# Row and column tiles in attention, no GpSimd low parts, a reordered router and constant matmuls in a two-layer decoder trunk

## The chip, the cores and the metric

The kernel runs on one core of one Trainium2 chip. The metric is the time of one execution on the device in microseconds (us), the median over runs. Times inside an execution come from one profiled execution and count from the start of its span. The engines are TensorE (PE in the rows), VectorE (DVE), ScalarE (ACT), GpSimd (POOL) and SyncE (SP); SyncE and ScalarE issue transfers.

## What is computed

Two layers of a decoder trunk on 256 rows of 1024 numbers, and a last RMSNorm. The reference, cut to what matters here:

```python
h = rmsnorm(x, norm1);  proj = h @ w_in            # q, k, v | u, g | merge logits
q, k = apply_rope(q), apply_rope(k)                # 3 groups x 8 heads x 64
for gi, (window, dilation) in enumerate(((128, 1), (512, 4), (2048, 16))):
    o, lse = dilated_window_attention(q[gi], k[gi], v[gi], window, dilation)
attn = sum over groups of softmax(lse) * o         # 8 heads x 64
rec = rg_lru(causal_conv(u));  lru_out = gelu(g) * rec
mixed = gate0 * (attn @ w_proj_attn) + gate1 * (lru_out @ w_proj_lru)
x = x + mixed @ w_out
h2 = rmsnorm(x, norm2)
g_idx = argmax(h2 @ wg + bg);  top 2 of the 4 experts of that group
x = x + sum over the chosen experts of w * (silu(h2 @ w_gate) * (h2 @ w_up)) @ w_down
```

Everything is float32.

## The kernel before, in words

Each engine has its own instruction queue, written out by hand, and they meet through semaphores; one loop runs over the two layers. Rows are held as two tiles of 128, so 256 rows are NT = 2 tiles.

At the top of a layer ScalarE sums squares, GpSimd raises to the power -1/2, VectorE normalises (`xn`, L741) and TensorE transposes `xn` in 16 pieces (L1205). The projections then go in 44 units of weights, 128x2048 each (1 MB), in the order u, q, k, v, g, merge, LRU projection (pl), attention projection (pa) and output (wo). SyncE fetches them into a ring of three slots. Each is split in two parts whose sum is the float32 number: ScalarE copies it to the rounded type fp32r (`high`, L346), and the rest is a subtraction (`low`), whose columns 0 to 1279 go to VectorE (L657) and 1280 to 2047 to GpSimd (L591). TensorE makes three products of each weight tile, high x high, high x low and low x high (`feat_unit` L1097 to L1099, `tok_unit` L1082 to L1084). An activation is split in the same way.

Attention of head h goes between units 22 + 2h and 24 + 2h. Scores: six products for three groups (L1227 for the second row tile with 256 keys, L1230 for the first with 128), all with the 64 rows of the array in which this head's q and k lie. VectorE scales, masks and takes the maximum, ScalarE the exponential; after the next unit TensorE transposes the nine blocks of probabilities (L1289), ScalarE copies them to `pT`, and after the second unit nine products with v follow, the transposed probabilities stationary and 64 columns of v moving (L1301, L1305). VectorE divides by the sum (L856) into `attn`, which TensorE transposes after the last head (L1313); ScalarE and VectorE split it (L519, L907) for the pa units.

The boundary to the experts: VectorE adds the output projection to x (L937), ScalarE sums squares, GpSimd adds the two halves and raises to the power (L619, L598, L601), TensorE transposes x (L1144), ScalarE copies it, and TensorE forms 20 router logits per row (L1325, small weights `cur`). VectorE scales x to `h2` (L947), and picks groups and experts in a chain of small operations in which each waits for the one before (L953 to L996: `lg`, `goh`, `sel`). Five products with a triangle (`tri`) and ones give each row its rank in its expert (L1332 to L1336); VectorE turns ranks into selection matrices (L664). Ahead of them in TensorE's queue stand four products that clear the sums (`zero_sums`, L1130).

Experts go in eight pairs per layer, in a loop: a gather by products with the selection matrices (L1120, 32 matmuls of 128x128 with 128 moving columns), gate, up and down products in two column halves of the array (L1158), a scatter (L1109, L1110). Their weights come through a ring of 12 MB that reuses buffers of the first stage.

At the start SyncE issues x, then the constants (small weights, identity, triangle, rank numbers, cos, sin, masks), then the weights. The last RMSNorm (L1060) waits for a row of norm weights that ScalarE issues behind the last sums of squares.

## Time and profile before

| | us |
|---|---|
| median of three runs | 1190.8 (1188.64 to 1191.29) |
| profiled execution | 1190.31 |
| its span | 1188.4 |

| engine | busy us | share of the span | instructions |
|---|---|---|---|
| TensorE | 1113.6 | 94% | 6530 |
| VectorE | 508.4 | 43% | 727 |
| ScalarE | 394.3 | 33% | 512 |
| GpSimd | 265.7 | 22% | 123 |

TensorE's mean granted clock is 0.963 of full speed. Busy time is an average over stages: TensorE is the engine to look at, and where it waits another engine's line decides. Of GpSimd's 265.7 us 243.1 are the low parts of the weights.

### The profile page before, as it was taken

The numbers are of one execution on the slowest core, as the hardware profiler recorded it, in microseconds if no ns is written. First come the engines' busy times: TensorE is split into PE (matmuls) and PEld (weight loads), VectorE is DVE, ScalarE is ACT, GpSimd is POOL, SyncE is SP. The second block draws the span as 40 slices with busy tenths as digits, with TensorE's granted clock in tenths as the row PEclk, the third lists the DMA queues.
The fourth block names the chain that finished last, engine by engine and source line by source line (L and its number), as shares of the span: only waits on it lengthen the run. The fifth ranks groups of instructions, "written<-read, shape, count | busy, mean of one in ns | idle before, by whom it ended". The sixth has DMA issues, their size and how long they took to land.

```text
span 1188.4 us, 17579 instructions
## 1 busy us (share of the span) xinstructions
PE 1113.6 (94%) x6530; PEld 807.0 (68%) x6530; DVE 508.4 (43%) x727; ACT 394.3 (33%) x512; POOL 265.7 (22%) x123
## 2 busy tenths in 40 slices
PE   5998999999879999999799979999999799999995
PEld 5886799999764444444388868999988644444442
DVE  6859537644641111111287784384445411111112
ACT  4574445444320111111255634455533211111111
POOL 4344352244320000000043424324342200000000
PEclk9999999999978999999989989999989699999998
DMA  8433543435556999999644445423363489999993
GB/s 317 164 120 142 182 173 107 143 143 201 207 213 271 411 421 422 421 422 421 285 178 177 143 143 176 142 107 138 112 268 148 204 356 424 422 421 423 421 421 132
DMA packets 42551, 301.32 MB, mean 254 GB/s; under 512 B 4720, under 2 KB 5360, under 8 KB 6256
## 3 DMA queue, kind: packets, MB, share of 16 engines
q1 hardware_dynamic: 41760, 296.72, 63.2%
q10 hardware_dynamic: 720, 3.67, 0.8%
q8 instruction: 42, 0.69, 0.2%
q14 instruction: 29, 0.24, 0.1%
HBM read 299.32 MB, written 1.05 MB: 253 GB/s over the span
## 4 chain that ended last, share of the span: by engine, by line
PE 63%; issue 20%; POOL 10%; DVE 5%; ACT 1%; DMA 1%; DVEq 0%; POOLq 0%; ACTq 0%
PE pS L1158 29%; POOL low L591 10%; PE pair L1097 3%; PE pS L1120 3%; PE pair L1099 3%; PE pair L1098 3%; PE pO L1120 3%; PE pair L1082 3%; PE pair L1084 3%; PE pair L1083 3%; PE pair L1109 2%; PE pair L1110 1%; PE pS L1227 1%; PE pO L1301 1%; DVE low L657 1%
## 5 line engine op out<-in xcount | busy, mean ns | idle before, releaser
L591 POOL TENSOR_TENSOR low<-raws,high 128x768 fp32r<-128x768 f32 x88 | 243.1, 2769 | 387.9 <-ACT high L346 387.9
L657 DVE TENSOR_TENSOR low<-raws,high 128x1280 fp32r<-128x1280 f32 x88 | 143.6, 1633 | 131.3 <-ACT high L346 131.1
L346 ACT ACTIVATE high<-raws 128x2048 fp32r<-128x2048 f32 x88 | 168.5, 1919 | 41.0 <-PE pair L1099 26.6
L1158 PE MATMUL pS<-wide,s 128*64 128x512 f32 x768 | 171.0, 594 | 0.0
L1097 PE MATMUL pair<-act_h,high 128*128 128x256 f32 x512 | 148.9, 291 | 2.9 <-POOL low L591 2.3
L1082 PE MATMUL pair<-high,act_h 128*128 128x512 f32 x352 | 142.5, 405 | 5.7 <-DVE act_l L923 3.5
L1099 PE MATMUL pair<-act_h,low 128*128 128x256 f32 x512 | 146.4, 286 | 0.0
L1098 PE MATMUL pair<-act_l,high 128*128 128x256 f32 x512 | 146.3, 286 | 0.0
L1083 PE MATMUL pair<-low,act_h 128*128 128x512 f32 x352 | 138.5, 393 | 0.0
L1084 PE MATMUL pair<-high,act_l 128*128 128x512 f32 x352 | 138.5, 393 | 0.0
L1158 PEld LDWEIGHTS pS<-wide,s 128*64 128x64 f32 x768 | 53.8, 137 | 101.6 <-issue 100.4
L1158 PE MATMUL pS<-raws,s 128*64 128x512 f32 x384 | 119.0, 611 | 0.0
L598 POOL TENSOR_SCALAR rstd<-ss 128x1 f32<-128x1 f32 x10 | 4.2, 423 | 495.5 <-ACT s L351 494.6
L1097 PEld LDWEIGHTS pair<-act_h,high 128*128 128x128 f32 x512 | 99.8, 195 | 5.1 <-DVE act_l L752 3.7
L1098 PEld LDWEIGHTS pair<-act_l,high 128*128 128x128 f32 x512 | 99.8, 195 | 0.0
L1099 PEld LDWEIGHTS pair<-act_h,low 128*128 128x128 f32 x512 | 99.7, 195 | 0.0
L1158 PEld LDWEIGHTS pS<-raws,s 128*64 128x64 f32 x384 | 35.1, 141 | 71.1 <-issue 70.9
L1082 PEld LDWEIGHTS pair<-high,act_h 128*128 128x128 f32 x352 | 67.0, 190 | 20.2 <-issue 4.6
L1084 PEld LDWEIGHTS pair<-high,act_l 128*128 128x128 f32 x352 | 66.9, 190 | 14.6
L1083 PEld LDWEIGHTS pair<-low,act_h 128*128 128x128 f32 x352 | 67.1, 191 | 13.1
L710 DVE SCALAR_TENSOR_TENSOR lru_l<-pS,ws,lru_h 128x512 fp32r<-128x512 f32 x32 | 24.0, 750 | 101.3 <-ACT lru_h L379 101.3
L691 DVE SCALAR_TENSOR_TENSOR s<-s,pS 128x512 f32<-128x512 f32 x16 | 11.0, 687 | 121.8 <-ACT s L369 121.8
(217 smaller groups left out, 1805.3 us busy)
## 6 DMA issues: line engine op xcount, KB each, us to landing
raws<-stream SPq DMA_DIRECT2D x136, 1024.0 KB, 4.9
wide<-stream SPq DMA_DIRECT2D x96, 1024.0 KB, 14.3
v<-stream SPq DMA_DIRECT2D x16, 1024.0 KB, 15.3
at<-stream SPq DMA_DIRECT2D x16, 1024.0 KB, 13.1
s<-stream SPq DMA_DIRECT2D x16, 1024.0 KB, 15.0
at<-blockdiag ACTq DMA_DIRECT2D x2, 1024.0 KB, 5.2
v<-norm_rows ACTq DMA_DIRECT2D x3, 512.0 KB, 7.5
xs<-x_in SPq DMA_DIRECT2D x1, 1024.0 KB, 4.9
```

The source lines that it names most:

```text
L346: nc.scalar.activation(high[:, s, :], raws[:, s, :], ACT.Copy).then_inc(high_ready, 1)
L591: nc.gpsimd.tensor_tensor(low[:, s, POOL_AT:UCOL], raws[:, s, POOL_AT:UCOL], high[:, s, POOL_AT:UCOL].bitcast(f32), ALU.subtract).then_inc ...
L657: nc.vector.tensor_tensor(low[:, s, 0:POOL_AT], raws[:, s, 0:POOL_AT], high[:, s, 0:POOL_AT].bitcast(f32), ALU.subtract).then_inc(low_dve, 1)
L710: nc.vector.scalar_tensor_tensor(y_l[:, cols], bank[1 + half], ws[:, 0:1], y_h[:, cols].bitcast(f32), ALU.mult, ALU.subtract).then_inc([fl ...
L1082: mm(outs[t], xh(k0 + k, t), high[:, slot, w], start=start and k == 0, stop=False)
L1083: mm(outs[t], xh(k0 + k, t), low[:, slot, w], start=False, stop=False)
L1084: ins = mm(outs[t], xl(k0 + k, t), high[:, slot, w], start=False, stop=stop and k == 3)
L1097: mm(o, high[:, slot, w], xh[:, k, :], start=k == 0, stop=False)
L1098: mm(o, high[:, slot, w], xl[:, k, :], start=False, stop=False)
L1099: ins = mm(o, low[:, slot, w], xh[:, k, :], start=False, stop=k == ktiles - 1)
L1120: ins = mm(bank[2 + half][:, (c % 4) * P:(c % 4 + 1) * P], part[:, t, c * P:(c + 1) * P], pe_01[:, t, :], start=n == 0, stop=n == 3)
L1158: ins = mm(out[rows, :], x[:, k0 + k, rows], ring[2 * j + a][:, k * 512:(k + 1) * 512], start=start and k == 0, stop=stop and k == 3)
```

## The change

- Scores: the weight columns of q and k of group 2 are swapped in pairs beforehand, so that group 2 of a head lies in the other 64 rows of the array than groups 0 and 1. The six products alternate between the two, and each group's scores have a bank of PSUM of their own.
- Products with v: v is stationary, `pT` moves, and two heads are done together in two column halves, after every second head (`PV_STEPS`). The result is already transposed; `attn` and its transposes fall away. The division by the sum moves to VectorE ahead of the transposes of the probabilities, which move to the middle of the second unit.
- VectorE makes the whole low part of a weight, and the low part of `h2`; GpSimd keeps only the power.
- Boundary: x of tile 0 is transposed inside the last unit, its logits follow at once; only half of tile 1 remains behind the unit. `h2` is made without the reciprocal root, which ScalarE and VectorE apply when they split it. Two small operations of the selection move behind it, one falls away, and three products instead of five stand ahead of the ranks.
- Constant matmuls: 32 products of ones with ones (`keep_warm`), at the top of each layer and between the logits and `zero_sums`. Nothing reads them.
- Start and end: x comes in two transfers, the constants are issued by ScalarE, and the last row of norm weights is issued in the loop behind each layer's experts.

```diff
+PV_STEPS = {2 * ATT0 + 4 * c + 4: c for c in range(HEADS // 2)}
...
+            eng.dma_start(smalls[:, :, :], small).then_inc(const_in, 16)
+            eng.dma_start(ident[:, :], tables[:, 0:128]).then_inc(const_in, 16)
+            eng.dma_start(v[:, 0, 0:P], tables[:, 128:256]).then_inc(const_in, 16)
+            eng.dma_start(s2[:, 0:768], masks).then_inc(mask_in, 16)
...
+                            eng.wait_ge(pv_done, l * 4 + c + 1)
+                            nc.scalar.activation(aT_h[:, c, :], pO[:, 0:S], ACT.Copy).then_inc(aT_high, 1)
...
+                    eng.wait_ge(rstd_ready, l * 4 + t + 3)
                     eng.wait_ge(h2_ready, l * 2 + t + 1)
-                    nc.scalar.activation(h2_h[:, t, :], h2[:, t, :], ACT.Copy).then_inc(h2_high, 1)
+                    nc.scalar.activation(h2_h[:, t, :], h2[:, t, :], ACT.Copy, scale=rstd[:, t:t + 1]
+                                         ).then_inc(h2_high, 1)
...
+                load_row(LAYERS)
...
-                nc.gpsimd.tensor_tensor(low[:, s, POOL_AT:UCOL], raws[:, s, POOL_AT:UCOL],
-                                        high[:, s, POOL_AT:UCOL].bitcast(f32), ALU.subtract
-                                        ).then_inc(low_pool, 1)
...
-                nc.vector.tensor_tensor(low[:, s, 0:POOL_AT], raws[:, s, 0:POOL_AT],
-                                        high[:, s, 0:POOL_AT].bitcast(f32), ALU.subtract
-                                        ).then_inc(low_dve, 1)
+                nc.vector.tensor_tensor(low[:, s, :], raws[:, s, :], high[:, s, :].bitcast(f32), ALU.subtract
+                                        ).then_inc(low_ready, 1)
...
+                                nc.vector.tensor_scalar(pr, pr, rden[:, t:t + 1], None, ALU.mult
+                                                        ).then_inc(scaled, 1)
...
+                                if t == 0:
+                                    eng.wait_ge(wo_tile0, l + 1)
+                                else:
+                                    eng.wait_ge(w_used, done)
...
+                def low_h2(t, half):
+
+                    cols = slice(512 * half, 512 * half + 512)
+                    eng.wait_ge(h2_high, l * 2 + t + 1)
+                    nc.vector.scalar_tensor_tensor(h2_l[:, t, cols], h2[:, t, cols], rstd[:, t:t + 1],
+                                                   h2_h[:, t, cols].bitcast(f32), ALU.mult, ALU.subtract
+                                                   ).then_inc(h2_low, 1)
...
+                low_h2(1, 0)
...
-                chain.link(nc.vector.tensor_scalar(rank[:, :, 0:NE], rank[:, :, 0:NE], -1.0, None, ALU.add))
                 slots_of(main, 0)
-                chain.link(nc.vector.tensor_reduce(over[:, :], pO[:, 128:128 + NE], AX.X, ALU.max))
+                low_h2(0, 1)
+                low_h2(1, 1)
...
+            def transpose_tile(l, t):
+
+                eng.wait_ge(x_mixed, l * 3 + t + 2)
+                for c in range(4):
+                    ins = nc.tensor.transpose(bank[t][:, c * P:(c + 1) * P], xs[:, t, (4 + c) * P:(5 + c) * P],
+                                              ident[:, :])
+                ins.then_inc(x2T_done, 1)
+
+            def keep_warm(count):
+
+                for _ in range(count):
+                    mm(bank[1][:, 0:P], ones[:, :], ones[:, :], start=True, stop=True)
...
+                keep_warm(WARM)
...
-                        for g in range(GROUPS):
+                        for t, g in ((1, 0), (1, 2), (1, 1), (0, 2), (0, 0), (0, 1)):
                             c = 4 * g + head // 2
-                            mm(pS[:, g * S:(g + 1) * S], qT[hp, c, P:S], kT[hp, c, :], start=True, stop=True)
-                        for g in range(GROUPS):
-                            c = 4 * g + head // 2
-                            ins = mm(pS[:, 768 + g * P:768 + (g + 1) * P], qT[hp, c, 0:P], kT[hp, c, 0:P],
+                            row = ((head + g // 2) % 2) * HD
+                            hp = slice(row, row + HD)
+                            col, w = (g * 512, S) if t else (g * 512 + S, P)
+                            ins = mm(pS[:, col:col + w], qT[hp, c, t * P:(t + 1) * P], kT[hp, c, 0:w],
                                      start=True, stop=True)
                         ins.then_inc(qk_done, 1)
...
+                                           wo_tile0 if end else None,
+                                           (lambda: transpose_tile(l, 0)) if end else None)
...
+                            for kb in range(2):
+                                for g in range(GROUPS):
+                                    for a in range(2):
+                                        h = 2 * c + a
+                                        ins = mm(pO[a * HD:(a + 1) * HD, kb * P:S],
+                                                 v[:, kb, g * 512 + h * HD:g * 512 + (h + 1) * HD],
+                                                 pT[:, a, (3 * g + 2 * kb) * P:(3 * g + 2 + kb) * P],
+                                                 start=kb == 0 and g == 0, stop=kb == 1 and g == GROUPS - 1)
...
-                for half in range(2):
-                    if half:
-                        transpose_x(l, 1, l * 3 + 2, pS)
-                    eng.wait_ge(x2T_ready, l * 4 + 2 * half + 2)
-                    for t in range(NT):
-                        for k in range(4 * half, 4 * half + 4):
-                            ins = mm(logits[t], x2T[:, k, t * P:(t + 1) * P],
-                                     cur[:, C_RW + 20 * k:C_RW + 20 * (k + 1)], start=k == 0, stop=k == KD - 1)
-                ins.then_inc(logits_done, 1)
-
+
+                def route(t, ks):
+                    for k in ks:
+                        ins = mm(logits[t], x2T[:, k, t * P:(t + 1) * P],
+                                 cur[:, C_RW + 20 * k:C_RW + 20 * (k + 1)], start=k == 0, stop=k == KD - 1)
+                    return ins
+
+                eng.wait_ge(x2T_ready, l * 4 + 3)
+                route(0, range(KD)).then_inc(logits_done, 1)
+                route(1, range(4))
+                transpose_tile(l, 1)
+                eng.wait_ge(x2T_ready, l * 4 + 4)
+                route(1, range(4, KD)).then_inc(logits_done, 1)
+                keep_warm(WARM)
...
-                mm(pO[:, 128:144], ones[:, :], sel[:, 0, :], start=True, stop=False)
-                mm(pO[:, 128:144], ones[:, :], sel[:, 1, :], start=False, stop=True).then_inc(rank_done, 1)
-                eng.wait_ge(h2_low, l * 2 + 2)
+                mm(pO[:, 80:96], tri[:, :], sel[:, 1, :], start=False, stop=True).then_inc(rank_done, 1)
+                mm(pS[:, 0:NE], ones[:, :], sel[:, 0, :], start=True, stop=False)
+                mm(pS[:, 0:NE], ones[:, :], sel[:, 1, :], start=False, stop=True).then_inc(total_done, 1)
...
+            if kind in "qk" and c % A == 1024:
+                w = w.reshape(D, HEADS // 2, 2, HD)[:, :, ::-1].reshape(D, 512)
```

TensorE's queue from the end of head 1's second unit to head 2's scores, before (`at` holds `pT`, `raws` holds q and k, `pO` and `pS` are PSUM):

```order
L1097 MATMUL pair<-act_h,high 128x256
L1098 MATMUL pair<-act_l,high 128x256
L1099 MATMUL pair<-act_h,low 128x256
L1301 MATMUL pO<-v,at 128x64 [waits attn_ready,pT_ready]
L1301 MATMUL pO<-v,at 128x64 x5
L1305 MATMUL pO<-v,at 128x64 x3
L1215 REGISTER_ALU
L1227 MATMUL pS<-raws 128x256 [waits pT_ready,pair_read1]
L1227 MATMUL pS<-raws 128x256 x2
L1230 MATMUL pS<-raws 128x128 x3
```

and after, at the same place, the end of the second unit first:

```order
L1107 MATMUL pair<-act_h,high 128x256
L1108 MATMUL pair<-act_l,high 128x256
L1109 MATMUL pair<-act_h,low 128x256
L1334 MATMUL pO<-at,v 64x256 [waits pair_read1,pair_read0,pT_ready]
L1334 MATMUL pO<-at,v 64x256 x5
L1334 MATMUL pO<-at,v 64x128 x6
L1240 REGISTER_ALU
L1254 MATMUL pS<-raws 128x256 [waits pT_ready,pair_read1]
L1254 MATMUL pS<-raws 128x256 x2
L1254 MATMUL pS<-raws 128x128 x3
```

Nine products of 64 columns per head became twelve of 256 and 128 columns for heads 0 and 1 together; before head 1's scores none stand any more.

TensorE's queue behind the last output unit, before (`xs` is x, `cur` the router's weights):

```order
L1144 MATMUL pS<-ident,xs 128x128 [waits x_mixed]
L1144 MATMUL pS<-ident,xs 128x128 x3
L1142 REGISTER_ALU
L1144 MATMUL pS<-ident,xs 128x128 [waits x_mixed]
L1144 MATMUL pS<-ident,xs 128x128 x3
L1322 REGISTER_ALU
L1325 MATMUL pO<-cur,s 128x20 [waits x2T_ready]
L1325 MATMUL pO<-cur,s 128x20 x3
L1325 MATMUL pS<-cur,s 128x20 x4
L1130 MATMUL pair<-lru_h,att_h 128x512 [waits m_y_zero]
L1130 MATMUL pair<-lru_h,att_h 128x512 x3
L1332 MATMUL pO<-sel,tri 128x16 [waits sel_ready]
```

and after (`pS<-ones` are the constant matmuls):

```order
L1344 MATMUL pO<-cur,s 128x20 [waits x2T_ready,rw_ready]
L1344 MATMUL pO<-cur,s 128x20 x7
L1344 MATMUL pS<-cur,s 128x20 x4
L1163 REGISTER_ALU
L1165 MATMUL pS<-ident,xs 128x128 [waits x_mixed]
L1165 MATMUL pS<-ident,xs 128x128 x3
L1344 MATMUL pS<-cur,s 128x20 [waits x2T_ready]
L1344 MATMUL pS<-cur,s 128x20 x3
L1172 MATMUL pS<-ones 128x128 x32
L1140 MATMUL pair<-lru_h,att_h 128x512 [waits m_y_zero]
L1140 MATMUL pair<-lru_h,att_h 128x512 x3
L1358 MATMUL pO<-sel,tri 128x16 [waits sel_ready]
```

The first rows after are all of tile 0 and the half of tile 1 that was there; four transposes and four products remain, and then the constant matmuls stand ahead of the zero sums and of `sel`.

TensorE's queue at the top of the program, before:

```order
L1200 UNCONDITIONAL_BRANCH [waits table_zero,const_in]
L1200 ISA
L1205 MATMUL pair<-ident,s 128x128 [waits xn_ready]
L1205 MATMUL pair<-ident,s 128x128 x7
L1202 REGISTER_ALU
L1205 MATMUL pair<-ident,s 128x128 [waits xn_ready]
```

and after:

```order
L1224 UNCONDITIONAL_BRANCH [waits table_zero,const_in]
L1172 MATMUL pS<-ones 128x128 x32
L1227 ISA
L1230 MATMUL pair<-ident,s 128x128 [waits xn_ready]
L1230 MATMUL pair<-ident,s 128x128 x7
L1227 REGISTER_ALU
```

The constant matmuls stand between the wait for the constants and the wait for `xn`.

## Rows read from the trace of the kernel before

**Rows 1.** Timeline of TensorE, end of head 0: start, busy us, instruction, [idle before <-releaser].
```profile
177.01 1.45 PE L1301 MATMUL pO<-v,at 128*128 128x64 f32 x12
...
179.06 1.56 PE L1227 MATMUL pS<-raws 64*128 64x256 f32 x6
180.46 0.83 PE L1230 MATMUL pS<-raws 64*128 64x128 f32 x6
181.21 0.39 PE L1097 MATMUL pair<-act_h,high 128*128 128x256 f32 x1
```

**Rows 2.** Timeline of TensorE, end of attention in layer 1.
```profile
297.32 1.09 PE L1313 MATMUL pS<-ident,at 128*128 128x128 f32 x8 [0.64 <-DVE at L856]
300.08 0.36 PE L1097 MATMUL pair<-att_h,high 128*128 128x256 f32 x1 [1.67 <-DVE att_l L907]
```

**Rows 3.** Timeline of TensorE, rotated k in layer 1.
```profile
120.75 0.47 PE L1280 MATMUL pO<-ident,v 128*128 128x128 f32 x1 [6.35 <-DVE v L820]
```

**Rows 4.** Groups of TensorE's instructions: busy us, mean ns | idle before, releasers.
```profile
L1082 PE MATMUL pair<-high,act_h 128*128 128x512 f32 x352 | 142.5, 405 | 5.7 <-DVE act_l L923 3.5 <-DVE low L657 2.2
```

**Rows 5.** Timeline of TensorE, boundary of layer 1.
```profile
336.60 0.96 PE L1325 MATMUL pO<-cur,s 128*128 128x20 f32 x8
...
342.18 2.06 PE L1130 MATMUL pair<-lru_h,att_h 128*128 128x512 f32 x4
```

**Rows 6.** Chain that ended last, boundary of layer 1: start, us, what.
```profile
342.78 0.23 DVE lg L953
...
345.22 2.20 DVE goh L974
...
349.49 0.20 DVE sel L996
...
352.00 3.68 PE pS L1120 x16
...
359.09 5.33 PE pS L1158 x16
```

**Rows 7.** Windows: us, busy us of each engine (instructions), PEclk, DMA share, GB/s.
```profile
336.80:341.90 5.10, 4.14 (x37) 3.91 (x37) 2.89 (x4) 3.43 (x7) 2.67 (x6) 1.00 0.75 276
352.00:359.10 7.10, 7.10 (x34) 6.98 (x36) 1.21 (x9) 0.60 (x1) 0.00 (x0) 0.50 0.00 0
433.80:437.90 4.10, 4.10 (x39) 4.03 (x38) 0.69 (x1) 1.08 (x2) 0.00 (x0) 1.00 1.01 422
596.40:604.90 8.50, 7.93 (x36) 7.53 (x37) 5.91 (x10) 6.06 (x10) 1.15 (x1) 0.50 0.65 246
884.80:891.60 6.80, 5.91 (x28) 5.94 (x29) 2.24 (x3) 1.71 (x1) 3.13 (x1) 0.50 0.54 196
```

**Rows 8.** Timeline of TensorE, tops of layer 1 and layer 2.
```profile
16.76 0.38 PE L1097 MATMUL pair<-act_h,high 128*128 128x256 f32 x1 [2.30 <-POOL low L591]
...
596.41 3.67 PE L1205 MATMUL pair<-ident,s 128*128 128x128 f32 x16 [7.69 <-issue]
```

**Rows 9.** Timeline of VectorE, end of the program.
```profile
1182.75 2.48 DVE L1060 SCALAR_TENSOR_TENSOR s<-xs,rstd,v 128x1024 f32<-128x1024 f32 x2 [4.56 <-DMA v<-norm_rows]
```

**Rows 10.** Timeline of TensorE, expert products in two column halves.
```profile
388.81 3.60 PE L1158 MATMUL pS<-raws,s 128*64 128x512 f32 x16
```

**Rows 11.** Timeline of VectorE, before the wait of rows 3.
```profile
91.38 1.48 DVE L657 TENSOR_TENSOR low<-raws,high 128x1280 fp32r<-128x1280 f32 x1
92.78 2.28 DVE L831 TENSOR_TENSOR s<-s 128x2048 f32<-128x2048 f32 x1
95.10 3.81 DVE L832 SCALAR_TENSOR_TENSOR s<-s 128x2048 f32<-128x2048 f32 x1
...
101.61 0.69 DVE L820 TENSOR_TENSOR v<-v 128x512 f32<-128x512 f32 x1
...
103.59 2.03 DVE L820 TENSOR_TENSOR v<-v 128x512 f32<-128x512 f32 x1
```

**Rows 12.** DMA issues on the page: KB each, median us from issue to landing.
```profile
v<-norm_rows ACTq DMA_DIRECT2D x3, 512.0 KB, 7.5
```

More of the change, by code:

```diff
@@ L153, in build @@
         ws = sb("ws", [P, 1])
+        warm = sb("warm", [P, 1])
+        four = iota[:, 2 * CAP:2 * CAP + EG]
         xn = s0[:, 0:2048].rearrange("p (t d) -> p t d", t=NT)
@@ L607, in _ @@
                     settled(eng)
-                    power(t, l * 6 + t + 2)
-                for u in range(SLOTS):
-                    split_w(l, u)
+                    power(t, l * 4 + t + 2)
                 eng.wait_ge(xT_done, l * 4 + 4)
@@ L638, in _ @@
                 eng.wait_ge(ss_ready, LAYERS * 2 + t + 1)
-                power(t, LAYERS * 6 + t + 2)
+                power(t, LAYERS * 4 + t + 2)
         @block.vector
@@ new lines, in _ @@
+                        if kind == "wo" and i == 22:
+                            for t in range(NT):
+                                if t == 0:
+                                    eng.wait_ge(wo_tile0, l + 1)
+                                else:
+                                    eng.wait_ge(w_used, done)
+                                nc.vector.tensor_tensor(xs[:, t, 512:D], xs[:, t, 512:D],
+                                                        pair[b][:, t * 512:(t + 1) * 512], ALU.add
+                                                        ).then_inc(x_mixed, 1)
+                                eng.wait_ge(x_mixed, l * 3 + t + 2)
+                                nc.vector.tensor_tensor(h2[:, t, 512:D], xs[:, t, 512:D], nrow[:, 512:D], ALU.mult
+                                                        ).then_inc(h2_ready, 1)
@@ L950, in _ @@
-                eng.wait_ge(logits_done, l + 1)
-                for t in range(NT):
                     ps = logits[t]
@@ L1073, in unit_there, with tok_unit @@
             def unit_there(count):
-                eng.wait_ge(low_dve, count + SLOTS)
-                eng.wait_ge(low_pool, count + SLOTS)
-            def tok_unit(slot, xh, xl, outs, k0, start, stop):
+                eng.wait_ge(low_ready, count + SLOTS)
+            def tok_unit(slot, xh, xl, outs, k0, start, stop, tile0=None, between=None):
                 for t in range(len(outs)):
                     for k in range(4):
+                        if between is not None and t == 1 and k == 2:
+                            between()
                         w = slice(k * 512, (k + 1) * 512)
@@ L1084, in tok_unit, with feat_unit @@
                         ins = mm(outs[t], xl(k0 + k, t), high[:, slot, w], start=False, stop=stop and k == 3)
+                    if tile0 is not None and t == 0:
+                        ins.then_inc(tile0, 1)
                 return ins
-            def feat_unit(slot, xh, xl, out, ktiles, first_of=None):
+            def feat_unit(slot, xh, xl, out, ktiles, first_of=None, between=None):
                 width = UCOL // ktiles
                 for f in range(width // P):
+                    if f and between is not None:
+                        between()
                     o = out[:, f * S:(f + 1) * S]
@@ L1236, in _, with transpose_probs @@
                         last = n == GROUP_UNITS[i] - 1
+                        def transpose_probs():
+                            eng.wait_ge(scaled, l * 16 + 2 * head + 2)
+                            for blk in range(9):
+                                g, part = (blk // 2, 1 + blk % 2) if blk < 6 else (blk - 6, 0)
+                                ins = nc.tensor.transpose(pS[:, (3 * g + part) * P:(3 * g + part + 1) * P],
+                                                          probs[:, blk * P:(blk + 1) * P], ident[:, :])
+                            ins.then_inc(pT_done, 1)
+                        mid = transpose_probs if 0 <= head < HEADS and n == 1 else None
                         if kind in ("u", "g", "m"):
-                            ins = feat_unit(u % SLOTS, hT_h, hT_l, outs[n], KD, l if u == 0 else None)
+                            ins = feat_unit(u % SLOTS, hT_h, hT_l, outs[n], KD, l if u == 0 else None, mid)
                         elif kind in ("q", "k", "v"):
@@ L1255, in _ @@
                         if p == W_UNITS - 1:
-                            transpose_x(l, 0, l * 3 + 1, pair[1])
+                            transpose_x(l)
                         if 5 <= p <= 8:
@@ L1392 @@
         for kind, c in zip(GROUP_KINDS, cols):
-            (k_units if kind in "qkv" else f_units)(row, w_in[l][:, c:c + 512])
+            w = w_in[l][:, c:c + 512]
+            if kind in "qk" and c % A == 1024:
+                w = w.reshape(D, HEADS // 2, 2, HD)[:, :, ::-1].reshape(D, 512)
+            (k_units if kind in "qkv" else f_units)(row, w)
             row += 2
```

270 lines of the change are left out of this document (114 added, 156 removed).

## The prediction

> **What bounds the kernel now.** I read the page first, whose busy shares stand in the table above, then TensorE's timeline stretch by stretch, then the windows with the granted clock, and last the timeline of VectorE where TensorE waits for it. TensorE is busy nearly throughout, so time can be won only where its work gets shorter, or in the few holes that it has. In the projection stage it runs without a hole from unit to unit; what stands between the units is the attention. Head 0 shows it: the products with v run from 177.01 to 179.06 and the next head's scores from 179.06 to 181.21, when the next unit starts [rows 1]. That is 2.05 + 2.15 us for each of 16 heads. The holes are these: at the end of attention TensorE waits 0.64 us for the scaling and 1.67 us for the low part of the attention output [rows 2]; for the rotated k it waits 6.35 us, once in a layer [rows 3]; units of wide products wait 5.7 us in the whole run, 3.5 of it for the low part of the mixed rows and 2.2 for the low part of a weight [rows 4]. The largest hole is the boundary to the experts: the last unit's products end where the router's begin, at 336.60, the gather begins at 352.00, and between them stand logits, a chain of small VectorE operations and the selection [rows 5, 6]. There the clock counts too: the first gather ran wholly at a granted clock of 0.50 (1.2 GHz), while the same gather of a later pair ran at 1.00 (2.4 GHz) [rows 7]. The expert pairs themselves are dense and the change leaves them alone. At the top of layer 2 TensorE starts only at 596.41, after 7.69 us in which it waited for nothing that the profile shows [rows 8]. At the end the last scaling waits 4.56 us for a row of norm weights [rows 9].
>
> **The change part by part.** All sums are made against the profiled execution, 1190.3 us, which is 0.5 us under the median of the runs.
>
> *Scores.* The same six products per head are issued, but group 2 lies in the other 64 rows of the array and alternates with groups 0 and 1. If two row halves work side by side, the half with two groups sets the time: two thirds of 2.15 is 1.43 us, and I take 1.5, since the order ends with two products in one half. That is -0.65 x 16 = **-10.4** (bounds: 0 and -11.5). No row shows two row halves at once. The nearest is the expert products, two column halves that alternate: 16 passes of 512 columns in 3.60 us, 0.225 each [rows 10], while a pass of 256 columns in the scores takes (180.46 - 179.06) / 6 = 0.233 alone. So halves do overlap there, almost fully.
>
> *Products with v.* Now v is the stationary operand and two heads fill the two column halves: per head three products over 256 query columns and three over 128. By the scores' rows these cost 0.467 and (181.21 - 180.46) / 3 = 0.25 us, so 2.15 us per head. Side by side a pair of heads takes 2.15 in place of 4.10: -1.95 x 8 = **-15.6**; one after the other 4.30, which is +1.6 in all. I take the first, as it is just the form of [rows 10]. The scaling of the probabilities moves ahead of their transposes. It is hidden, since these now stand half a unit (some 2.9 us) later. Without that cover two operations over 1152 columns, about 1.5 us by the 0.69 us for 512 columns in [rows 11], would show in every head.
>
> *End of attention.* The transposes of the output fall away with their waits. From the end of the products with v (297.32 - 0.64) to the first dependent unit pass 3.4 us [rows 2]. A copy and a subtraction of 256 columns remain, each under the 0.69 us of [rows 11], with hand-overs 1.2 us: -2.2 per layer. In layer 2 this hole also dropped the clock: 884.8 to 891.6 ran at 0.50 with 5.91 us of work [rows 7], which is worth 2.6 us and should go with the hole. Together **-7.0** (bounds -3 and -7.5).
>
> *No GpSimd low parts.* VectorE's share of a split grows from 1280 to 2048 columns: from 1.48 us to the 2.28 us that a like operation on 128x2048 took, +0.8. Against it stands what GpSimd cost it: the next operation of that size took 3.81 us and another 12 us later as much, and an addition took 2.03 us that elsewhere takes 0.69 [rows 11]. In the chain of VectorE that ends the rotary wait there are five splits (+4.0) and some 4.9 us of such stretching, so the wait shrinks by 0.9: **-2** for two layers (bounds +8 if nothing comes back, -10 if the splits cost nothing). The 5.7 us of [rows 4] sit behind VectorE work that is stretched in the same way; I take **-3.5** (bounds 0, -5.7).
>
> *Boundary.* Before, two additions, eight transposes, two copies and both halves of the logits lie between 336.60 and 342.18. Now tile 0 goes through inside the last unit, and one addition, four transposes, one copy and four products are left: about half, so the logits end near 339.5. From the first logit to the selection VectorE took 6.9 us, 2.2 of it one 128x8 comparison [rows 6] that, beside neighbours of 0.2 us, was only held up; so the selection stands at about 345. On TensorE 32 constant matmuls and then the zero sums are queued ahead of the products of the selection, and these of everything in the expert stage. The constant matmuls have the form of the gather (128x128, 128 columns). They start near 339.5, and before the change the clock still stood at 1.00 from 336.8 to 341.9, through the sparse work of the router [rows 7]. The 16 later gathers, each some 4.1 us of nothing else on TensorE, ran at 1.00 throughout, as the one in [rows 7]. So I take the clock as held: 32 matmuls take 4.2 us, the zero sums half of 2.06, and TensorE is there at 344.7, as the selection comes. From selection to gather passed 2.3 us at half clock with five products; with three, one VectorE operation fewer and full clock 1.4. The gather begins at about 346.5 in place of 352.0 (-5.5), takes 4.2 in place of 7.1 and the first expert products 3.6 in place of 5.33 (-4.6): **-20** for two layers. Bounds: if the clock has fallen before the constant matmuls start they take 7.1 us, the zero sums 2.06, and the gather begins at 350.3: -3.4 in all; at best -22.
>
> *Layer tops.* The same 32 matmuls stand ahead of the transposes. In layer 2 TensorE is the late one, and cold: 596.4 to 604.9 at 0.50 [rows 7]. They cost 7.0 us, of which some 1.6 come back, as the first unit, from about 600.6 on, ran at half clock there and will start later: +5.4. In layer 1 they wait for the constants, whose issue moves from SyncE's queue to ScalarE's, beside x and three weight units. A transfer of 512 KB on that queue took 7.5 us [rows 12]; at this pace 0.98 MB takes 14 us, so the matmuls start at some 15. At best they start some 2 us ahead of where the transposes did before (16.76 - 2.30 - 3.67 = 10.8 [rows 8]), when these had the constants and waited for x. With 7.0 for the matmuls, 3.67 for the transposes and half a microsecond of hand-over the first unit starts between 20 and 26 in place of 16.76; +3 and +9 are the bounds and I take +6. Together **+11.4**.
>
> *End.* The last row of norm weights is fetched in the loop, not after it. Of 4.56 us some 1.1 remain for the last tile's sum of squares and power: **-3.4** (bounds 0, -4.6).
>
> Sum: -10.4 - 15.6 - 7.0 - 2 - 3.5 - 20 + 11.4 - 3.4 = -50.5, so **1140 us**.
>
> The Trainium skill, TensorEngine Tiling (Array Packing), Key Properties, says that a change of tiling mode, though not of the tile, drains TensorE, and that tiles work independently. By it the alternation inside a head would be free; the 0.225 us of [rows 10] agree for columns, and no row shows it for rows.
>
> **The rivals.** *A, the clock falls first.* In the hole of 7.69 us ahead of 596.41 it had fallen, as the transposes behind it ran at half pace at once (3.67 us for 16 [rows 8]); between 336.6 and 339.5 the router's sparse work leaves it 2.9 us to fall. Then the constant matmuls run at 0.50 and nothing is held: +16.6, 1156 us; for one layer alone 1148. For it: the first gather, 7.1 us of nothing but such matmuls, did not raise the clock [rows 7]. Against it: before the change it had not fallen 5 us after the last dense unit there.
>
> *B, the tiles do not overlap.* Scores 0 and products +1.6: 1140 + 27.6 = 1167; if only the row halves fail, 1150. Against the second: [rows 10].
>
> *C, the constant matmuls raise the clock at the layer tops.* Then half of them and the 16 transposes (3.67 us [rows 8]) run at full clock, and the first unit too: about 9 us less, 1131. The Trainium skill, TensorE: Matmul & The Clock Gate, Part 1, says that sustained activity releases the throttle, which would bring this about. The first gather of [rows 7] speaks against it, 7.1 us at 0.50.
>
> *D, slower.* TensorE drains at each change of half. There are four changes in a head's scores and eleven in a pair's products: 64 + 88 = 152. On top of B it decides from (1190.3 + 2.4 - 1167) / 152 = 0.17 us each. The tail of a pass in [rows 1] (1.56 - 1.40 = 0.16) paid once gives 1191, paid twice, with a weight load behind it, 1215. Against it: [rows 10] alternates at every pass.
>
> **How the numbers follow.** My forecast has 0.50 (its own range 1133 to 1148), A 0.25, B 0.13, C 0.07, D 0.05. The range 1130 to 1161 holds the forecast, A, C and the row half of B, and leaves out the rest of B and D. 0.2% (2.4 us) is about what a measurement of this kernel can tell from no change. Faster has all but D and the bad end of B together with late constants: 0.94; same 0.02; slower 0.04.
>
> **What would show it.** Between two units at an even head only about 1.5 us of scores, at an odd one 2.15 + 1.5; the last pair's output to the first dependent unit 1.2 us; no fall of the clock near 342 and a gather at about 346.5 that takes 4.2 us; the first transposes at 596.4 + 7.0 relative to the layer's start; scaling at the end right behind the power. The prediction is wrong if the constant matmuls at the boundary run at 0.22 us each, if the scores still take 2.15, or if VectorE's larger splits open waits at units that had none.

## The result and the profile after

The changed kernel takes 1163.8 us (median of four, 1162.63 to 1165.76) against 1191.05 for the kernel before beside it: a ratio of 0.9765, interval 0.9750 to 0.9781. It is faster, as forecast, but by 27 us and not by 50; the time lies above the range of 1130 to 1161. In the profiled executions the span went from 1188.4 to 1161.0 us.

Marks on TensorE's timeline of both kernels, each the start of the named work, show where it went. Two values are layer 1 and layer 2; a wide unit is one whose products move 512 columns, the first unit's move 256.

| stretch | before | after | difference | forecast |
|---|---|---|---|---|
| start to first unit, layer 1 | 16.76 | 29.11 | +12.35 | +6 |
| first unit to first wide unit, both layers | 25.85, 26.27 | 23.32, 23.33 | -5.5 | see text |
| first wide unit to first scores | 119.64, 120.96 | 116.96, 115.53 | -8.1 | see text |
| first scores to attention projection | 137.83, 137.82 | 123.76, 123.76 | -28.1 | -30.4 |
| attention projection to logits | 36.52, 39.14 | 36.82, 35.35 | -3.5 | see text |
| logits to gather | 15.40, 15.41 | 14.38, 15.87 | -0.6 | -11 |
| gather to the first unit of layer 2 | 248.64 | 256.04 | +7.4 | +0.8 |
| gather of layer 2 to the end | 248.16 | 246.77 | -1.4 | -8 |

The forecast for the three stretches marked "see text" was -8.1 in all (splits, waits, clock at the end of attention); they gave -17.1, of which 3.8 are the first units at full clock (1.8 and 2.0, see the run without constant matmuls); of that the forecast booked 1.6, with the top of layer 2. The last two stretches hold the experts (forecast -4.6 in each layer), the top of layer 2 (+5.4) and the end (-3.4).

**Attention.** TensorE's timeline after, behind head 1: start, busy us, instruction.

```profile
197.76 2.17 PE L1334 MATMUL pO<-at,v 128*64 128x256 f32 x24
199.86 1.57 PE L1254 MATMUL pS<-raws 64*128 64x256 f32 x12
201.36 0.38 PE L1107 MATMUL pair<-act_h,high 128*128 128x256 f32 x1
```

Against [rows 1]: a pair's products with v take 199.86 - 197.76 = 2.10 us in place of 4.10 (forecast 2.15), a head's scores 1.50 in place of 2.15 (forecast 1.5).

**Splits.** VectorE's timeline after at the place of [rows 11], then TensorE's at the place of [rows 3].

```profile
101.35 2.28 DVE L646 TENSOR_TENSOR low<-raws,high 128x2048 fp32r<-128x2048 f32 x1
...
105.87 2.29 DVE L820 SCALAR_TENSOR_TENSOR s<-s 128x2048 f32<-128x2048 f32 x1
...
127.77 0.48 PE L1317 MATMUL pO<-ident,v 128*128 128x128 f32 x1 [3.28 <-DVE v L808]
```

The operation that took 3.81 us before takes 2.29; a split takes 2.28, as priced. The wait for the rotated k is 3.28 us in place of 6.35. One of 0.82 us stands two units earlier, where 0.62 stood before. Of the wide units' 5.7 us of waits [rows 4] 0.7 are left, as the row of their group after shows:

```profile
L1088 PE MATMUL pair<-high,act_h 128*128 128x512 f32 x352 | 141.3, 401 | 0.7 <-DVE act_l L906 0.7
```

**Layer tops.** TensorE's timeline after, first of layer 1, then of layer 2 (compare [rows 8]).

```profile
18.05 7.06 PE L1172 MATMUL pS<-ones 128*128 128x128 f32 x32 [18.05 <-DVE mask L711]
24.92 3.63 PE L1230 MATMUL pair<-ident,s 128*128 128x128 f32 x16
29.11 0.39 PE L1107 MATMUL pair<-act_h,high 128*128 128x256 f32 x1 [0.56 <-DVE act_l L734]
...
589.33 7.06 PE L1172 MATMUL pS<-ones 128*128 128x128 f32 x32 [7.68 <-issue]
596.20 3.04 PE L1230 MATMUL pair<-ident,s 128*128 128x128 f32 x16
600.39 0.39 PE L1107 MATMUL pair<-act_h,high 128*128 128x256 f32 x1 [1.15 <-DVE act_l L734]
```

The constant matmuls take 7.06 us in each layer, as priced for half clock. Windows of the top of layer 2 (us, busy us of each engine, granted clock, DMA share, GB/s):

```profile
589.40:596.10 6.70, 6.70 (x32) 6.70 (x32) 2.24 (x2) 0.00 (x0) 0.00 (x0) 0.50 0.46 159
...
598.50:599.20 0.70, 0.70 (x7) 0.50 (x5) 0.00 (x0) 0.61 (x2) 0.00 (x0) 1.00 0.00 0
```

The clock stayed at 0.50 through the constant matmuls and reached 1.00 in the transposes behind them. (In layer 1 the windows read 1.00 over the same matmuls, but the pace is the same 0.22 us each, so there the pace decides.) In layer 1 they start only at 18.05, behind VectorE's wait for the constants (VectorE's timeline after):

```profile
17.02 0.23 DVE L709 CAST tri<-v 128x128 fp32r<-128x128 f32 x1 [15.10 <-DMA sin<-tables]
```

**Boundary.** TensorE's timeline after, from the end of the last output unit to the gather (compare [rows 5]).

```profile
329.97 1.86 PE L1344 MATMUL pO<-cur,s 128*128 128x20 f32 x16
331.67 1.05 PE L1344 MATMUL pS<-cur,s 128*128 128x20 f32 x8
332.57 0.64 PE L1165 MATMUL pS<-ident,xs 128*128 128x128 f32 x4
333.99 1.07 PE L1344 MATMUL pS<-cur,s 128*128 128x20 f32 x8 [0.79 <-DVE s L947]
334.90 6.38 PE L1172 MATMUL pS<-ones 128*128 128x128 f32 x32
341.08 2.02 PE L1140 MATMUL pair<-lru_h,att_h 128*128 128x512 f32 x4
342.90 0.21 PE L1358 MATMUL pO<-sel,tri 128*128 128x16 f32 x1
...
344.35 0.47 PE L1130 MATMUL pS<-att_h,act_h 128*128 128x128 f32 x1 [0.39 <-DVE att_h L652]
```

VectorE's timeline after, the end of the selection, and windows after (us, busy us of each engine, granted clock, DMA share, GB/s).

```profile
338.87 0.19 DVE L992 TENSOR_TENSOR sel<-goh,oh_sum 128x32 fp32r<-128x32 f32 x1
```

```profile
333.80:335.60 1.80, 1.61 (x14) 1.61 (x15) 1.43 (x6) 0.15 (x1) 0.00 (x0) 1.00 0.98 405
...
336.20:341.00 4.80, 4.80 (x24) 4.80 (x24) 3.10 (x21) 0.77 (x5) 0.00 (x0) 0.50 1.01 425
344.30:351.40 7.10, 7.05 (x34) 6.93 (x34) 2.58 (x11) 0.60 (x1) 0.00 (x0) 0.50 0.02 6
...
902.30:904.10 1.80, 1.72 (x8) 1.72 (x9) 0.96 (x4) 0.04 (x1) 0.00 (x0) 0.50 1.02 428
```

The selection is ready at 339.06, nine microseconds behind the unit's end where it took thirteen before (349.69 - 336.60 [rows 5, 6]). But TensorE takes it only at 342.90: the constant matmuls and the zero sums are in front of it. The clock was at 1.00 when the constant matmuls began at 334.90 and fell under them, so they ran mostly at half pace, and the gather took 7.1 us at 0.50 as before [rows 7]. At the boundary of layer 2 it had fallen already under the last logits, before the constant matmuls began at 904.10.

**End.** VectorE's timeline after: the wait of [rows 9] is gone, and the scaling waits for the power alone.

```profile
1154.62 1.28 DVE L1065 SCALAR_TENSOR_TENSOR s<-xs,rstd,v 128x1024 f32<-128x1024 f32 x1 [1.18 <-POOL rstd L601]
```

### The profile page after: what moved, and what is told of

Same layout as the page of the kernel before. It is cut to its first block, busy times and chain, and to the rows that moved or that the text cites. A ratio compares the mean times of both kernels' runs of the same rounds, so it can differ in the third digit from the quotient of the medians.

```text
span 1161.0 us, 17314 instructions
## 1 busy us (share of the span) xinstructions
PE 1105.9 (95%) x6546; PEld 795.9 (69%) x6546; DVE 531.2 (46%) x757; ACT 396.2 (34%) x516; POOL 10.4 (1%) x27
## 4 chain that ended last, share of the span: by engine, by line
PE 86%; DVE 6%; issue 3%; ACT 3%; DMA 1%; ACTq 0%; DVEq 0%; POOL 0%; POOLq 0%
PE pS L1182 29%; PE pair L1107 7%; PE pair L1108 7%; PE pair L1109 7%; PE pair L1088 5%; PE pair L1089 5%; PE pair L1090 5%; PE pS L1130 3%; PE pO L1130 3%; PE pS L1172 2%; PE pS L1254 2%; PE pair L1119 2%; DVE low L646 2%; PE pair L1120 1%; PE pS L1266 1%
## 5 line engine op out<-in xcount | busy, mean ns | idle before, releaser
L646 DVE TENSOR_TENSOR low<-raws,high 128x2048 fp32r<-128x2048 f32 x88 | 200.7, 2288 | 120.8 <-ACT high L340 120.8
L1090 PEld LDWEIGHTS pair<-high,act_l 128*128 128x128 f32 x352 | 66.4, 189 | 14.4
L357 ACT ACTIVATE s<-pS 128x512 f32<-128x512 f32 x18 | 10.8, 598 | 154.0 <-PE pS L1130 154.0
L374 ACT ACTIVATE lru_h<-pS,ws 128x512 fp32r<-128x512 f32 x32 | 22.0, 687 | 119.7 <-PE pS L1182 119.7
## 6 DMA issues: line engine op xcount, KB each, us to landing
v<-stream SPq DMA_DIRECT2D x16, 1024.0 KB, 15.5
```

What stands on the lines that cost most here:

```text
L646: nc.vector.tensor_tensor(low[:, s, :], raws[:, s, :], high[:, s, :].bitcast(f32), ALU.subtract).then_inc(low_ready, 1)
L1090: ins = mm(outs[t], xl(k0 + k, t), high[:, slot, w], start=False, stop=stop and k == 3)
```

## The experiments

Each time stands beside the kernel before on the same chip, with the ratio's interval.

**No constant matmuls.**

```diff
             with eng.Fori(0, LAYERS) as l:
-                keep_warm(WARM)
...
-                keep_warm(WARM)
                 zero_sums(main, l)
```

> The changed kernel (1163.8 us) without both sets of constant matmuls. Theory: they neither hold nor raise the clock and are only queued work. At the boundary the selection stood at 339.06 us and TensorE took it at 342.96, so each boundary gets about 3.9 us shorter; at the tops 7.0 us go and some 2 come back, as the first unit runs at half clock: about 5 us each. Together 18 us less, about 1146. Rival: they do hold or raise the clock, and without them as much is lost at 1.2 GHz as their own time: 1160 to 1170.

Measured: 1144.0 us, ratio 0.9591 (0.9567 to 0.9615). Close to the theory's 1146. TensorE's timeline at the boundary of layer 1, where the last unit ended at 325.59:

```profile
330.52 1.41 PE L1140 MATMUL pair<-lru_h,att_h 128*128 128x512 f32 x4
334.73 0.38 PE L1356 MATMUL pO<-sel,tri 128*128 128x16 f32 x1 [2.80 <-DVE sel L992]
...
343.37 6.10 PE L1182 MATMUL pS<-raws,s 128*64 128x512 f32 x16
```

TensorE now waits 2.80 us for the selection instead of the selection for TensorE. The gather begins 10.8 us behind the unit's end (336.35 - 325.59), in the changed kernel 14.4; so the constant matmuls cost 3.6 us there, and the clock is 0.50 either way. At the tops the first unit starts 6.1 us earlier in layer 1 (22.99), and in layer 2 11.7 us behind the expert stage, not 18.7; 1.8 and 2.0 us of that go back, because the first unit then runs at half clock for a while (25.10 and 25.37 us to the first wide unit, against 23.32 and 23.33).

**Constant matmuls at the router alone.**

```diff
             with eng.Fori(0, LAYERS) as l:
-                keep_warm(WARM)
```

> The changed kernel with the constant matmuls at the router alone. Theory: only the tops get shorter, about 5 us each, 1154. Rival: at the tops they pay for themselves, since the first unit ran at full clock behind them: 1162 to 1166.

Measured: 1151.1 us, ratio 0.9663 (0.9638 to 0.9688). So 12.7 us of the 19.8 were at the tops and 7.1 at the router, 3.5 for each boundary. The rival for the tops falls. Nor is a first unit at full clock owed to the constant matmuls alone: here it took 23.33 and 23.32 us without them at the tops.

**Constants on SyncE's queue.**

```diff
             for t in range(NT):
                 eng.dma_start(xs[:, t, :], x[:, t, :]).then_inc(x_in[t], 16)
+            eng.dma_start(smalls[:, :, :], small).then_inc(const_in, 16)
...
+            eng.dma_start(s2[:, 0:768], masks).then_inc(mask_in, 16)
```

> The changed kernel with the constants issued by SyncE between x and the weights again. Theory: they came late (VectorE's cast of the triangle at 17.02 us) because they share the transfers with 3 MB of weights; on SyncE's queue they are ahead of the weights and there by about 9 us, TensorE starts some 9 us earlier, about 1155. Rival: they are late because of what is moved at the start at all, whatever the queue: within 2 us of 1163.8.

Measured: 1156.0 us, ratio 0.9693 (0.9669 to 0.9717). The constant matmuls start at 10.12 in place of 18.05. The page's part on DMA issues, of the first 40 us, gives the time from issue to landing of the identity and the rank numbers, in the changed kernel:

```profile
iota<-tables ACTq DMA_DIRECT2D x1, 66.0 KB, 12.6
ident<-tables ACTq DMA_DIRECT2D x1, 64.0 KB, 7.8
```

and with the constants on SyncE's queue:

```profile
iota<-tables SPq DMA_DIRECT2D x1, 66.0 KB, 3.9
ident<-tables SPq DMA_DIRECT2D x1, 64.0 KB, 4.6
```

The same bytes land in 0.3 to 0.6 of the time when they stand ahead of the weights in one queue. On the other queue, beside the weights, they land later, the last of them by 8.7 us. The Trainium skill, DMA: Bandwidth & Descriptors, Queues, rings and completion order, says that each transfer engine goes round between the queues it has work for, a packet at a time; the longer times in the second queue agree, though no row here shows single packets.

**Scores in one row half.**

```diff
-                            row = ((head + g // 2) % 2) * HD
+                            row = (head % 2) * HD
...
-            if kind in "qk" and c % A == 1024:
-                w = w.reshape(D, HEADS // 2, 2, HD)[:, :, ::-1].reshape(D, 512)
```

> The changed kernel with all six products of a head's scores in the same 64 rows, the banks of PSUM as changed. Theory: row halves overlap and the scores go from 1.50 back to 2.15 us per head, +10.4 us, about 1174. Rival: the separate banks made the scores short: within 2 us of 1163.8.

Measured: 1170.3 us, ratio 0.9821 (0.9795 to 0.9847). A head's scores, TensorE's timeline:

```profile
184.36 2.23 PE L1254 MATMUL pS<-raws 64*128 64x256 f32 x12
...
186.52 0.38 PE L1107 MATMUL pair<-act_h,high 128*128 128x256 f32 x1
```

2.16 us, in place of 1.50: the row halves, not the banks, make the scores short, and 16 heads give some 10.5 us, as the theory had it. The total grew by only 6.5. Of the rest 1.5 us are the clock: the attention projection of layer 1 took 11.77 us here and 13.26 in the changed kernel, where the clock fell in it. Another 1.2 went at the boundary of layer 2 (14.7 us from logits to gather in place of 15.87), where the clock fell only under the constant matmuls here.

**Both heads of a pair in one column half.**

```diff
-                                        ins = mm(pO[a * HD:(a + 1) * HD, kb * P:S],
+                                        ins = mm(pO[0:HD, kb * P:S],
...
-                                                 start=kb == 0 and g == 0, stop=kb == 1 and g == GROUPS - 1)
+                                                 start=kb == 0 and g == 0 and a == 0,
+                                                 stop=kb == 1 and g == GROUPS - 1 and a == 1)
```

> The changed kernel (1163.8 us) with both heads of a pair in the same column half of the array and of PSUM; they add up there and the other half is left unwritten, so the attention output is changed. Theory: the column halves overlap, and without that a pair takes 4.2 in place of 2.1 us: 8 x 2.1 = +17, about 1181. Rival: the form with v stationary is as short by itself: within 3 us of 1163.8.

Measured: 1175.7 us, ratio 0.9873 (0.9849 to 0.9898). TensorE's timeline, the first pair:

```profile
196.38 4.11 PE L1334 MATMUL pO<-at,v 128*64 128x256 f32 x24
...
200.42 0.49 PE L1254 MATMUL pS<-raws 64*128 64x256 f32 x2
```

4.04 us in place of 2.10, which is what two heads cost before the change (4.10): the whole gain of this part is the overlap. 8 x 1.94 = 15.5; the total grew by 11.9, as the hole behind attention was 0.93 us here in place of 1.84, in each layer, and the clock did not fall in the attention projection of layer 1 (1.5).

**The kernel before, without GpSimd's share of the weights.**

```diff
-                nc.gpsimd.tensor_tensor(low[:, s, POOL_AT:UCOL], raws[:, s, POOL_AT:UCOL],
...
-                nc.vector.tensor_tensor(low[:, s, 0:POOL_AT], raws[:, s, 0:POOL_AT],
+                nc.vector.tensor_tensor(low[:, s, :], raws[:, s, :],
```

> The kernel before (1191 us), with the whole low part of the weights on VectorE and nothing else changed. Theory: this part alone gives most of the 14 us that the stages with splits gained beyond the attention, as every VectorE operation beside GpSimd was stretched: 1177 to 1181. Rival: these came from the other VectorE edits, and the larger splits give back only what the prediction said, some 5.5 us: 1184 to 1188.

Measured: 1180.5 us, ratio 0.9889 (0.9853 to 0.9924), 11.7 us less than the kernel before. TensorE's wait for the rotated k, the group of wide products, and the VectorE operation that took 3.81 us in [rows 11]:

```profile
116.63 0.69 PE L1264 MATMUL pO<-ident,v 128*128 128x128 f32 x2 [3.32 <-DVE v L805]
```

```profile
L1066 PE MATMUL pair<-high,act_h 128*128 128x512 f32 x352 | 142.1, 404 | 0.7 <-DVE act_l L908 0.7
```

```profile
94.73 2.29 DVE L817 SCALAR_TENSOR_TENSOR s<-s 128x2048 f32<-128x2048 f32 x1
```

All three are as in the changed kernel, so this edit alone shortens those waits and GpSimd was what stretched the operation. The rotary waits shrink by 6.0 us in the two layers (6.35 and 6.23 to 3.32 and 3.30), the wide units' waits by 5.0: most of the 11.7, of which the forecast of 5.5 was about half.

**Wide fill.** No constant matmuls at the tops; at the router twelve products of 512 columns.

```diff
             with eng.Fori(0, LAYERS) as l:
-                keep_warm(WARM)
...
-                keep_warm(WARM)
+                eng.wait_ge(main.y_zero, l + 1)
+                for _ in range(12):
+                    mm(pair[0][:, 0:512], pt_01[:, 0:P], y_h[:, 0:512], start=True, stop=True)
                 zero_sums(main, l)
```

> No constant matmuls at the tops, and at the router 12 products of 512 columns of cleared operands in place of the 32 constant ones of 128. Compared with the kernel without any (1144.0 us). Theory: it was the form; products of 512 columns raise the clock as the dense units do, so the gather runs at 1.00 (4.2 in place of 7.1 us) and the first expert products take 3.6 in place of 6.1 us, less up to 2 us by which the fill ends behind the selection: 1136 to 1142. Rival: any fill behind the router comes too late, the clock stays at 0.50 until the expert products, and the fill only delays: 1144 to 1149.

Measured: 1135.3 us, ratio 0.9529 (0.9510 to 0.9548), 8.7 us less than without any, just under the theory's range. TensorE's timeline and windows at the boundary of layer 1:

```profile
328.69 4.59 PE L1355 MATMUL pair<-lru_h,att_h 128*128 128x512 f32 x12
333.12 1.08 PE L1140 MATMUL pair<-lru_h,att_h 128*128 128x512 f32 x4
...
338.96 3.65 PE L1182 MATMUL pS<-raws,s 128*64 128x512 f32 x16
```

```profile
330.40:333.00 2.60, 2.60 (x8) 2.05 (x7) 2.10 (x17) 0.03 (x1) 0.00 (x0) 0.55 0.97 410
335.20:339.00 3.80, 3.75 (x34) 3.69 (x34) 2.57 (x11) 0.60 (x1) 0.00 (x0) 1.00 0.77 323
```

The clock had fallen here too (0.55), but rose within the fill; the gather ran at 1.00 in 3.7 us and the first expert products took 3.65 in place of 6.10. At the boundary of layer 2 the fill ran at 0.50, the clock rose in the zero sums behind it, of the same form, and the gather ran at 1.00.

**Narrow fill of the same operands.** The edit against the wide fill:

```diff
-                for _ in range(12):
-                    mm(pair[0][:, 0:512], pt_01[:, 0:P], y_h[:, 0:512], start=True, stop=True)
+                for _ in range(24):
+                    mm(pair[0][:, 0:P], pt_01[:, 0:P], y_h[:, 0:P], start=True, stop=True)
```

> As the wide fill (1135.3 us), but 24 products of 128 columns of the same cleared operands in place of 12 of 512, so about the same time on TensorE at half clock. Theory: the form decides; at 128 columns the clock stays at 0.50 through the fill and the gather, so the gather takes 7.1 and the first expert products 5 to 6 us again: 1143 to 1148. Rival: any dense fill of cleared operands raises it, and only the constant ones did not: 1134 to 1138.

Measured: 1145.3 us, ratio 0.9621 (0.9594 to 0.9649). TensorE's timeline and windows:

```profile
330.52 4.68 PE L1355 MATMUL pair<-lru_h,att_h 128*128 128x128 f32 x24
```

```profile
330.60:335.20 4.60, 4.60 (x26) 4.60 (x26) 3.62 (x26) 0.40 (x3) 0.00 (x0) 0.57 1.01 427
338.20:345.30 7.10, 7.03 (x34) 6.91 (x34) 2.60 (x12) 0.60 (x1) 0.00 (x0) 0.50 0.25 105
```

TensorE was without a gap for as long as in the wide fill, with the same operands, and the clock stayed at 0.50 through the gather; at the boundary of layer 2 as well. So it is the form of the products that made the difference of 9.9 us, and neither the operands nor the time for which they keep TensorE busy. The Trainium skill, TensorE: Matmul & The Clock Gate, Part 1, says that sustained activity releases the throttle; the wide fill agrees, but 7.06 us of the constant products without a gap did not do it at either top of the changed kernel.

That a product moves 128 columns is not the whole of its form. At the top of layer 2 of this run, where no constant matmuls stand, TensorE had waited 6.13 us when the 16 transposes began at 580.86, 128 columns and some 0.23 us each as well, and the clock rose before they ended (windows):

```profile
580.90:583.80 2.90, 2.90 (x14) 2.75 (x15) 2.40 (x5) 1.31 (x3) 0.74 (x2) 0.50 0.00 0
583.90:584.30 0.40, 0.37 (x3) 0.13 (x2) 0.40 (x1) 0.40 (x2) 0.00 (x0) 1.00 0.00 0
```

What sets the transposes apart from the constant products, no run here shows.

**No constant matmuls, constants on SyncE's queue.** The edits of the first and third experiment together.

> No constant matmuls, and the constants issued by SyncE between x and the weights. Compared with the kernel without constant matmuls (1144.0 us), whose first transposes start at 18.75 us for want of the constants. Theory: they start at about 10.8 as before the change, the first unit at about 16 in place of 23: 1137. Rival: the split of the first weights is late as well and takes the place of the wait: 1142 or more.

Measured: 1140.3 us, ratio 0.9570 (0.9550 to 0.9590). Between the two numbers, for the rival's reason: the transposes start at 10.76 as expected, but now the first unit waits for the low part of the activation, which VectorE makes behind the low part of the first weights (VectorE's timeline, then TensorE's), and starts at 17.7 and not at 16.

```profile
14.61 2.29 DVE L646 TENSOR_TENSOR low<-raws,high 128x2048 fp32r<-128x2048 f32 x1 [2.76 <-ACT high L349]
...
17.74 0.39 PE L1107 MATMUL pair<-act_h,high 128*128 128x256 f32 x1 [3.31 <-DVE act_l L734]
```

**Wide fill and constants on SyncE's queue.**

> The wide fill, and the constants on SyncE's queue. Theory: the two gains are in different places and add: 1135.3 less the 3.8 us that the queue gave without constant matmuls, 1131 to 1132. Rival: the clock's fall near 18 us, which the earlier start brought, eats it: 1134 or more.

Measured: 1131.5 us, ratio 0.9498 (0.9473 to 0.9523). The gains add. This version beats the changed kernel by 32 us and is the fastest that was run.

**Eight wide products.** The same with `range(8)`.

> As the one with wide fill and constants on SyncE's queue, with 8 in place of 12 wide products. Theory: the fill ends before the selection instead of just behind it and is long enough to raise the clock at one boundary and not surely at the other: within 4 us of it on either side, no gain from fewer. Rival: 8 do the same and end earlier: 1 to 2 us less.

Measured: 1134.0 us (1129.24 to 1137.12), ratio 0.9509 (0.9473 to 0.9546): not told apart from twelve by its time. In the profiled execution the fill of layer 1's boundary ended at 328.30 with the clock at 0.50; it rose in the zero sums behind it and fell again in the middle of the gather, at 333.2 (windows; the granted clock is the third number from the end):

```profile
324.80:328.30 3.50, 3.50 (x10) 2.73 (x9) 2.55 (x20) 0.00 (x0) 0.00 (x0) 0.50 1.00 424
331.10:333.20 2.10, 2.06 (x19) 2.06 (x19) 1.97 (x7) 0.00 (x0) 0.00 (x0) 1.00 1.02 433
333.30:336.20 2.90, 2.90 (x15) 2.86 (x14) 0.51 (x4) 0.60 (x1) 0.00 (x0) 0.50 0.01 3
```

## Why the prediction was wrong

**Boundary, the step that failed: "So I take the clock as held".** The term of -20 came out at about +1 (-0.6 to the gather, and the expert stages slower by 1.8 in all). Two things were wrong in it. First, the inference. That later gathers ran at 1.00 [rows 7] was read as "such matmuls hold the clock"; but those gathers stood between dense expert products of 512 columns. The constant matmuls stood behind five microseconds of the router's short products and waits, began at 1.00, and the clock fell under them. The narrow fill shows that products of this form did not bring it back, and the run with eight wide ones that even a gather that began at 1.00 can lose it. At layer 2's boundary the clock fell before the constant matmuls began, as in rival A. The argument against A, that before the change it had not fallen 5 us after the last dense unit, read layer 1 alone; at the boundary of layer 2, where the last unit ended at 924.83, it had fallen by 929.2 in the kernel before (window):

```profile
929.20:932.00 2.80, 2.80 (x13) 2.72 (x13) 1.64 (x4) 1.85 (x2) 2.31 (x2) 0.50 1.01 424
```

Second, the step "about half, so the logits end near 339.5". They ended 5.1 us behind the unit and not 2.9: the rows after count 24 passes for the twelve products of logits that stand ahead of tile 1's transposes, two passes each, which takes 2.6 us. Rival A had the mechanism and most of its price; that constant matmuls then stand in front of a selection that is ready was in the bound of that term (-3.4). The run without them shows it directly: the boundary of layer 1 gets 3.6 us shorter, that of layer 2 4.3.

**Layer tops.** Forecast +11.4, measured +19.2 less 3.8 for the first units at full clock. In layer 2 the term was right (+6.8 less 2.0, against 7.0 less 1.6); that the first unit would gain from a later start was partly luck, as it ran at full clock without the constant matmuls in one run and at half for a while in another. In layer 1 the first unit came 12.35 us later, past the bound of +9: the constants came at 17.0 and not at 15. The pace of one 512 KB transfer did not hold for seven smaller ones beside the weights; ahead of the weights, in the run with SyncE's queue, the same ones were there some 8 us earlier.

**No GpSimd.** The mechanism was right, the size too small: 11.7 us in the kernel before (9 to 17.5 by the interval of the ratio), against 5.5. The prediction let the rotary wait shrink by 0.9 us a layer, and it shrank by 3.0; it took 3.5 of the 5.7 us of [rows 4], and 5.0 went.

**Attention.** Row and column halves overlap as forecast from the expert products [rows 10]: 1.50 and 2.10 us. The end of attention kept a wait of 1.84 us in place of the forecast 1.2. In layer 2 the clock no longer fell there, as forecast; in layer 1, where it had not fallen before, it now did (13.26 us for work of 11.77). Why it falls in the one layer and not in the other is open.

**End.** -2.6 against -3.4: the first scaling waits 1.18 us for the power, and the second 0.76.

## What to carry to other kernels

A fill that is meant for the clock has to be tried against the same kernel without it: it is queued work, and here it stood in front of a result that was ready. That a form of matmul ran at full clock between dense work did not show what it holds or raises elsewhere; the same time of wider products did raise it here. Small transfers that gate the start were better off ahead of the large ones in one queue than beside them in another.

## What was not expected of the hardware

The constant products, 128 columns in fp32r, kept TensorE without a gap for 7.06 us at half pace (0.22 us each), at both layer tops of the changed kernel, without a rise within them; in layer 2 it came some 2 us into the transposes behind them. Among twelve of 512 columns it came within the fill's 4.6 us at layer 1's boundary. GpSimd's work cost VectorE beside it about as much as it saved: one operation took 3.81 us where it takes 2.29 without, 1.5 us more, while the 768 columns of a split that GpSimd took over cost VectorE 0.8 (2.28 against 1.48), and without GpSimd's share the kernel before was 11.7 us faster.
